# First scan ahead of the second output powers, decayed sample states in the parameter block, last states copied by ScalarE

### Which function is being tuned?

```python
dt = exp(log_dt); ar = exp(lr*dt)*cos(li*dt); ai = exp(lr*dt)*sin(li*dt)      # (64 groups, 64 states)
bu_r, bu_i = einsum('btgh,gph->btgp', u, bbr), einsum('btgh,gph->btgp', u, bbi)
bu_r[:, 0] += ar*h0r - ai*h0i;  bu_i[:, 0] += ar*h0i + ai*h0r                  # state given by the caller
s[t] = a * s[t-1] + bu[t]                                                      # complex scan over t
y = einsum(s_re, c_re) - einsum(s_im, c_im) + d_skip*u
out = gelu(y) @ w_glu_a * sigmoid(gelu(y) @ w_glu_b);  return out, s_re[:, -1], s_im[:, -1]
```

### What does the change do?

(1) The product of the given sample state with the fourth power of the decay is computed in the parameter block (`m.kept`), in front of the modulation, and no longer at the start of the recurrence; its zeros and those of `m.us` are set by GpSimd at the start of the parameter block. (2) `scan(0)` stands ahead of `generate(1)`. (3) The copy of the last states of a half leaves VectorE's scan; ScalarE makes it behind the gelus of the half. (4) TensorE waits for `pq_ready` itself and no longer for a semaphore that VectorE raised after it.

```diff
--- before.py
+++ after.py
@@ -231,7 +231,7 @@
             for n, (dst, value) in enumerate(((m.sct[:], 0.0), (m.ones[:], 1.0 / D), (m.eps[:], LN_EPS),
                                               (relx[32:33, :], NEG), (m.dskipd[:], 0.0),
                                               (signs[0:NP, :], 1.0), (signs[NP:P, :], -1.0),
-                                              (m.few[:, 0, :, :, 0:1], 1.0), (m.few[:, 1, :, :, 0:1], 0.0))):
+                                              (m.us[:, G:], 0.0), (m.kept[:, G:], 0.0), (m.few[:, 0, :, :, 0:1], 1.0), (m.few[:, 1, :, :, 0:1], 0.0))):
                 pool.memset(dst, value).then_inc(relx_set, 1)
                 pool.wait_ge(relx_set, n + 1)
             for out, src in tables:
@@ -474,9 +474,12 @@
             v.sem_inc(ends_used, 1)
             ch(tt(m.bsw[:], m.bsw[:], mix[:], ALU.subtract))
 
+            v.wait_ge(given_out, 15)
+            tt(m.kept[:, 0:G], m.h0s[:, 0, :], m.near[:, 0, :, ST], ALU.mult)
+            ch(tt(m.h0x[:, 0, :], m.h0x[:, 0, :], m.near[:, 1, :, ST], ALU.mult))
+            ch(tt(m.kept[:, 0:G], m.kept[:, 0:G], m.h0x[:, 0, :], ALU.add))
             v.wait_ge(mod_turned, SLOTS)
             v.wait_ge(b_out, 1)
-            v.wait_ge(given_out, 15)
             v.wait_ge(xs_turned, 1)
             bat = lambda j: m.bat[:, j * KT:(j + 1) * KT].rearrange("p (t o) -> p t o", o=1).to_broadcast([P, KT, NC2])
             mod = lambda j: m.ps[:, 7, j * KT * NC2:(j + 1) * KT * NC2].rearrange("p (t b) -> p t b", b=NC2)
@@ -698,8 +701,8 @@
         gy = m.gy
         gys = m.pt[0:NB, ROTC - PT0:NPT - PT0, :].rearrange("o r g -> o (r g)").rearrange("o (b t q) -> o b t q", b=2, t=ST)
         last_state = m.cs[:].rearrange("p n k b -> p (n k b)")
-        held, ss1, sx = sb("held", [P, G + GROUP]), m.h0x[:, 0, :], sb("sx", [P, 2, P])
-        ss, sout = held[:, 0:G], m.sout[:]
+        sx = sb("sx", [P, 2, P])
+        sout = m.sout[:]
 
         ada_in, ada_used, apart_ready = m.ring_in, S("ada_used"), S("apart")
         amod_done = S("amod")
@@ -709,12 +712,12 @@
         u_out, w_out, kb_ready, gelu_out, g_hi, xx_out = (
             S("u_out"), S("w_out"), S("kb"), S("gelu"), S("g_hi"), S("xx_out"))
         gs_out, lo_out = S("gs_out"), S("lo_out")
-        first_w, w_made, v_made, z_used, pq_ready, state_kept, ss_ready, st_copied = (
-            S("first_w"), S("w_made"), S("v_made"), S("z_used"), S("pq"), S("state_kept"), S("ss"), S("st_cp"))
+        first_w, w_made, v_made, pq_ready, state_kept, st_copied = (
+            S("first_w"), S("w_made"), S("v_made"), S("pq"), S("state_kept"), S("st_cp"))
         sx_out, vt_made = [S("sx_out0"), S("sx_out1")], S("vt_made")
         rot_ready, rot_in, zero_ready = S("rot"), [S("rot_in0"), S("rot_in1")], S("zero")
         dve_chain, pool_chain = S("dve"), S("pool")
-        zeros = [(sign[0:NP], 1.0), (sign[NP:P], -1.0), (kb[:, :, 0:(L - 1) * GC], 0.0), (before[:, :, :, 0:1], 0.0), (m.us[:, G:], 0.0), (held[:, G:], 0.0),
+        zeros = [(sign[0:NP], 1.0), (sign[NP:P], -1.0), (kb[:, :, 0:(L - 1) * GC], 0.0), (before[:, :, :, 0:1], 0.0), 
                  (m.hhi[:, :, SEQ + ST:NT].bitcast(F32), 0.0), (m.hlo[:, :, SEQ + ST:NT].bitcast(F32), 0.0)]
         blk = c.enter_context(nc.Block())
 
@@ -927,6 +930,8 @@
                                    Y.rearrange("c (g t h) -> c g t h", h=GC, t=L), ACT.Gelu_apprx_tanh)
                     act.activation(gys[:, i % 2, :, half].rearrange("b t (g h) -> b g t h", h=GC),
                                    YS.rearrange("b (g t h) -> b g t h", h=GC, t=ST), ACT.Gelu_apprx_tanh).then_inc(gelu_out, 1)
+                    act.wait_ge(pq_ready, n)
+                    act.copy(last_state[:, groups(n - 1)], before[:, (n - 1) % 2, :, NCK]).then_inc(state_kept, 1)
             keep_columns()
             act.wait_ge(gs_out, KT)
             act.copy(m.hhi[:, :, SEQ:SEQ + ST], gs[:]).then_inc(gs_out, 1)
@@ -984,7 +989,7 @@
 
                 pe.wait_ge(w_out, n + 1)
                 if n >= 1:
-                    pe.wait_ge(z_used, n)
+                    pe.wait_ge(pq_ready, n)
                 for g in range(HG):
                     pe.matmul(Z[:, g * P:(g + 1) * P], w[:, g, :], u[:, n % 3, g, :], start=True, stop=True)
                 for g in range(HG):
@@ -995,14 +1000,11 @@
                     pe.wait_ge(gelu_out, n - 2)
                 if n >= 5:
                     pe.wait_ge(gs_out, (n - 3) // 2)
-                if n == 0:
-                    pe.wait_ge(zero_ready, len(zeros))
-                    pe.wait_ge(ss_ready, 1)
-                for lhs, rhs in ((us, lambda g: w[:, g, :]), (held, lambda g: m.ident[:])):
+                for lhs, rhs in ((us, lambda g: w[:, g, :]), (m.kept, lambda g: m.ident[:])):
                     for g in range(HG):
                         j = n * HG + g
                         q = pe.matmul(XX[g * GROUP:(g + 1) * GROUP, :], lhs[:, j:j + GROUP], rhs(g),
-                                      start=(lhs is us), stop=(lhs is held))
+                                      start=(lhs is us), stop=(lhs is m.kept))
                 q.then_inc(xx_done, 1)
 
             def outputs(n):
@@ -1116,22 +1118,17 @@
                 v.scalar_tensor_tensor(xm[re], xs[im], -1.0, es[im, b], ALU.mult, ALU.mult)
                 ch(tt(xm[im], xs[re], es[re, b], ALU.mult))
                 tt(dst, dst, xm, ALU.add).then_inc(pq_ready, 1)
-                v.wait_ge(pq_ready, n + 1)
-                v.sem_inc(z_used, 1)
-                v.tensor_copy(last_state[:, groups(n)], before[:, b, :, NCK]).then_inc(state_kept, 1)
 
             for n in range(2):
                 input_powers(tt, ch, n, tg).then_inc(first_w, 1)
                 v.wait_ge(first_w, n + 1)
-            tt(ss, m.h0s[:, 0, :], m.near[:, 0, :, ST], ALU.mult)
-            ch(tt(ss1, ss1, m.near[:, 1, :, ST], ALU.mult))
-            tt(ss, ss, ss1, ALU.add).then_inc(ss_ready, 1)
             generate(0)
-            generate(1)
             for n in range(HALVES):
                 if n >= 4:
                     low_part(n - 4)
                 scan(n)
+                if n == 0:
+                    generate(1)
                 if n + 2 < HALVES:
                     generate(n + 2)
             for j in range(HALVES - 4, HALVES):
@@ -2580,7 +2577,7 @@
                     m.h0s, m.h0x = sb1("h0s", [P, NB, G]), sb1("h0x", [P, NB, G])
                     m.dskip, m.dskipd = sb1("dskip", [GC, G]), sb1("dskipd", [P, G, GC])
                     m.sct, m.fold = sb1("sct", [P, SCT0 + KT * GROUP]), sb1("fold", [P, UB * NC2])
-                    m.spread, m.us = sb1("spread", [P, 2, G]), sb1("us", [P, G + GROUP])
+                    m.spread, m.us, m.kept = sb1("spread", [P, 2, G]), sb1("us", [P, G + GROUP]), sb1("kept", [P, G + GROUP])
                     m.ring, m.xnat = sb1("ring", [P, ADAS, KT * WC]), sb1("xnat", [P, L, P])
                     m.both, m.part = sb1("both", [P, 2, GB // 2, NCK]), sb1("part", [P, GB // 2, NCK])
                     m.gy = sb1("gy", [P, 2, L, P])
```

### What did one profiled run look like?

How to read it: one execution, slowest core, us unless ns; L and a number is a source line. 1 busy time by engine, 2 the same in 40 slices (tenths; PEclk the granted TensorE clock), 3 DMA queues, 4 the chain that set the end, 5 groups by cost and what they waited for, 6 DMA issues and landing times. The chain is left out here.

```text
span 1738.8 us, 26601 instructions; the slowest of 8 cores (1723.9 to 1738.8 us)
## 1 busy us (share of the span) xinstructions
PE 1595.0 (92%) x11217; PEld 1503.8 (86%) x11217; DVE 901.4 (52%) x1451; ACT 421.6 (24%) x656; POOL 558.2 (32%) x398
## 2 busy tenths in 40 slices
PE   4599969999888999999999999999899997788997
PEld 3377768999778999999999999998799995578996
DVE  8689951434669474756575665715731113822002
ACT  3345533111651212212121213022420001500000
POOL 5778602432343332333242423244321212300000
PEclk9699989999989999999999999999999997977887
DMA  9578744232103232323232233210111213359830
GB/s 242 152 204 227 176 118 123 72 85 86 49 25 121 62 109 86 100 92 99 86 101 94 75 96 95 76 61 25 49 49 36 78 61 99 124 162 282 289 114 13
DMA packets 140362, 186.69 MB, mean 107 GB/s; under 512 B 6737, under 2 KB 97201, under 8 KB 140244
## 3 DMA queue, kind: packets, MB, share of 16 engines
q1 hardware_dynamic: 130932, 175.18, 34.1%
q0 software_dynamic: 2032, 6.13, 1.2%
q10 hardware_dynamic: 7280, 3.67, 0.8%
HBM read 170.64 MB, written 1.72 MB: 99 GB/s over the span
## 5 line engine op out<-in xcount | busy, mean ns | idle before, releaser
L1195 PE MATMUL ps<-hhi,first_whi 128*128 128x344 f32 x1344 | 437.9, 326 | 11.6 <-DVE first_wlo L1180 8.6
L1196 PE MATMUL ps<-hhi,first_wlo 128*128 128x344 f32 x1344 | 432.5, 322 | 0.0
L1197 PE MATMUL ps<-hlo,first_whi 128*128 128x344 f32 x1344 | 432.5, 322 | 0.0
L1195 PEld LDWEIGHTS ps<-hhi,first_whi 128*128 128x128 f32 x1344 | 255.9, 190 | 20.7 <-issue 8.9
L1196 PEld LDWEIGHTS ps<-hhi,first_wlo 128*128 128x128 f32 x1344 | 255.4, 190 | 1.2 <-issue 0.7
L1197 PEld LDWEIGHTS ps<-hlo,first_whi 128*128 128x128 f32 x1344 | 255.6, 190 | 0.0
L1195 PE MATMUL ps<-kk,first_whi 128*128 128x344 f32 x768 | 247.8, 323 | 6.9 <-DVE xv L1212 3.6
L1197 PE MATMUL ps<-kk,first_whi 128*128 128x344 f32 x768 | 246.2, 321 | 0.0
L1196 PE MATMUL ps<-kk,first_wlo 128*128 128x344 f32 x768 | 245.0, 319 | 0.0
L1180 POOL TENSOR_TENSOR first_wlo<-first_wraw,first_whi 128x2048 fp32r<-128x2048 f32 x26 | 121.4, 4670 | 250.7 <-ACT first_whi L1174 250.7
L1546 POOL TENSOR_TENSOR kk<-pair,kk 128x344 fp32r<-128x344 f32 x96 | 93.9, 978 | 187.9 <-ACT kk L1608 187.9
(11 more groups left out here) (464 smaller groups left out, 2529.3 us busy)
## 6 DMA issues: line engine op xcount, KB each, us to landing
e_raw<-mlp_w_in SPq DMA_DIRECT2D x32, 1024.0 KB, 14.6
ring<-w_ada_in SPq DMA_DIRECT2D x19, 1024.0 KB, 6.9
wraw<-mlp_w_in SPq DMA_DIRECT2D x16, 1024.0 KB, 5.6
first_wraw<-mlp_w_in SPq DMA_DIRECT2D x16, 1024.0 KB
tail<-w_ada_in SPq DMA_DIRECT2D x24, 512.0 KB, 3.8
mask<-w_ada_in SPq DMA_DIRECT2D x24, 512.0 KB
first_wraw<-w_kv_in SPq DMA_DIRECT2D x6, 1024.0 KB
wada<-w_ada_in SPq DMA_DIRECT2D x5, 1024.0 KB, 15.2
```

Source lines behind the costliest of these rows:

```text
L1195: pe.matmul(out, lhs[0], rhs[0], start=first, stop=False)
L1196: pe.matmul(out, lhs[1], rhs[0], start=False, stop=False)
L1197: return pe.matmul(out, lhs[0], rhs[1], start=False, stop=last)
```

### How fast was the old version?

| | |
|---|---|
| time, median of 3 runs | 1739.68 us (1737.64 to 1759.37) |
| profiled execution, its time / span of the slowest core | 1740.55 us / 1738.8 us |
| busy in the span: PE, DVE, ACT, POOL | 92%, 52%, 24%, 32% |
| busy in 140 to 180 us: PE, DVE, ACT, POOL | 38.78, 37.63, 22.57, 32.09 of 40 us |
| first instruction of the recurrence block (DVE) | 65.58 us |
| the three state operations L1126 to L1128 | from 72.23 us; 1.01, 1.13, 1.26 us |
| L1103 of scans 0, 1, 2, 3, 4 | 80.33, 91.01, 101.19, 110.56, 120.61 us |
| L1103 of scans 5, 6, 7, 8 | 130.45, 140.26, 150.10, 159.90 us |
| L1103 of scans 12, 13, 14, 15 | 199.39, 208.82, 218.23, 227.26 us |
| L1115 of scans 2 and 3, idle before it | 0.25 and 0.63 us |
| GpSimd's first input powers (L748) | 80.28 us |
| GpSimd's last instruction in the parameter block | 61.85 us, takes 1.26 us |
| first matmul of the GLU (L1195), behind the block | 254.10 us |

### What happened to the run time?

Slower: a run takes 0.84% more time than it did.

| | before | after |
|---|---|---|
| median time, 22 runs each | 1739.15 us | 1756.69 us |
| lowest and highest | 1718.30, 1882.17 us | 1737.12, 1778.98 us |
| ratio of the runs that are compared | | 1.0084, 95% interval 1.0048 to 1.012 |
| recurrence, median of 8 cores | 180.16 us | 186.45 us |
| first instruction of the recurrence, median of 8 cores | 66.58 us | 66.85 us |

The change made the kernel slower, by less than 2%. The ratio compares only runs in which neither half of the chip fell behind the other. It grew on every core: from 179.55 to 181.36 us before to 184.16 to 187.81 us after.

A forecast was written before the change was run, and what follows sets the result against it. VectorE was taken to bound the recurrence at 9.82 us a half, with a new ring of about 9.7 us replacing it. Terms -1 +0.8 +1.5 +0.3 gave about +1.5 us on some 1738.7: 1740 us, between 1732 and 1747.

The forecast's parts named there:

- The start gives nothing: Start of the recurrence: first scan comes forward, GpSimd's next input powers move later, scan 1 again starts near 91; no gain.
- scan 0 over 4 us sooner: Start of the recurrence: the three small state operations (3.4 us) leave and the first scan comes forward by over 4 us.
- about 85 us: GpSimd at the start: generating the second powers behind the first scan moves its next input powers from 80.3 to about 85.
- Taking the copy away leaves VectorE about 9.2 us of work.: Recurrence halves: without its 0.5 us copy VectorE has about 9.2 us a half, against 9.82, and no longer binds.
- A new ring closes through the gelus.: Recurrence: states, outputs, gelus, ScalarE's copy, then L1115 to L1118 form a ring of 9.7 us, 10.1 with ScalarE's regrouping.
- the prediction's terms for the ring (-1, +0.8, +1.5): Recurrence: about -1 us over nine halves, +0.8 in the last four halves, +1.5 in scans 2 and 3.
- +1.5 stood for scans 2 and 3: Scans 2 and 3, whose L1115 already waits for the outputs: the copy behind the gelus costs +1.5 us.
- +0.8 stood over four: Last four halves, at 9.4 us each before: the new ring costs +0.8 us.
- -1 us over nine halves: Nine halves with GpSimd busy: ring of 9.7 or 10.1 us against 9.82, nothing won, about -1 us in all.
- +0.3 us in the parameter block.: Parameter block: the three operations lie in front of the modulation and GpSimd, ending the block, shares with them; +0.3 us.
- The sum of +1.5 us: Whole kernel: -1 +0.8 +1.5 +0.3, about +1.5 us over a usual run of some 1738.7 us.
- The range of 1732 to 1747: Whole kernel time in us around a forecast of 1740; within 2% was given 0.98, slower 0.01, faster 0.01.

### Why was the prediction wrong?

The main cause of the slowdown is the new order at the start: with the second output powers behind scan 0, GpSimd's first input powers came 5.8 us later (20.46 us after the block's first instruction for 14.70), scan 1 2.3 us later, and with that order alone undone the recurrence fell from 186.45 to 181.75 us, 4.7 of the 6.3 us that it had grown by. The second cause is the place of the copy: with the copy alone put back on VectorE the recurrence was 183.75 us, 2.7 less. Both undone, it was 178.66 us, 1.5 less than before; that is what the moved products and TensorE's direct wait win. -1.5 + 5.1 + 2.7 is the 6.3 us, with the order taken at its cost beside a copy on VectorE (183.75 - 178.66).

**"The start gives nothing" (0 us).** This is the step that failed most. It let the time saved on VectorE ahead of the first scan pay for GpSimd's later input powers. The prediction had scan 0 over 4 us sooner; it was 3.1 us, and moving the products gave only 0.7 of it (with the products moved and order and copy as before, scan 0 came at 14.04 us after the block's first instruction instead of 14.75), though they had taken 3.4 us. What it left out is that GpSimd and VectorE work on SBUF in turns there: with the products gone, the three operations of the first output powers took 1.49, 1.60 and 1.71 us instead of 0.75, 0.75 and 0.76, since GpSimd was still making rotation tables. So GpSimd's first input powers, put by the prediction at about 85 us on a block that begins at 65.58, 19.4 us in, began 20.46 us in. From there to scan 1 it had about 6 us, and it took 7.2: GpSimd's first operation took 1.66 us instead of 1.11, VectorE stood idle for 4.71 us until GpSimd had made its product for the third half, and the operation that then stood ahead of scan 1 took 1.52 us instead of 0.76. Scan 1, forecast as unmoved, started 2.3 us later than before. Letting GpSimd make its input powers without waiting for the output powers brought scan 1 forward by 1.7 us, and no more, since it then waited for TensorE (1.86 us on one core): the input of the states stands behind rows of the banded kernel that need the second output powers, a second path through the moved work.

The loss didn't end with scan 1: from there to scan 4 it took 31.7 us instead of 29.6 (29.9 with the order undone). A good part of that goes with TensorE's granted clock, a term that the prediction does not have. Between these scans 30 of the 40 cores that ran the new order had a mean of 0.89 and took 31.2 us in the median, against 1 of 24 with the old order, whose other cores had 0.92 to 0.98 and took 28.6 to 30.9 us. What makes up the rest, up to 1 us at like clock, stays open.

**"Taking the copy away leaves VectorE about 9.2 us of work."** This was wrong, and it made the gain of the copy too large. With the copy on ScalarE and out of every wait, a half took 9.77 us, with VectorE idle for no more than 0.4 us of it on seven of the eight cores, in gaps of 0.2 us or less. The copy's 0.5 us had been mostly a wait for GpSimd's last table operation; with the copy gone the next operation of VectorE took 1.39 us instead of 0.75. The gain was 0.07 us a half, against a copy on VectorE (9.83 us).

**"A new ring closes through the gelus."** This was right in mechanism: VectorE waited for ScalarE's copy 13 times, 11.0 us in all, in the slowest core of the profiled execution, and with the same copy ahead of the gelus that wait vanished, and 3.3 us of recurrence with it. The size was off: the prediction's terms for the ring (-1, +0.8, +1.5) make +1.3 us, the copy's move cost 2.7. From scan 1 to scan 4, where +1.5 stood for scans 2 and 3, the copy's place cost 0.6 us (31.7 for 31.2 with the copy on VectorE). The last three halves, for which +0.8 stood over four, took 29.0 us instead of 27.7 with the copy on VectorE; the "-1 us over nine halves" was +0.8 over eight, as halves 4 to 12 took 79.7 us with the copy behind the gelus and 78.9 with it on VectorE, the order being the old one in both.

**"+0.3 us in the parameter block."** Not refuted, but not shown either: the recurrence began at 66.85 us instead of 66.58 in the median of the cores, while the cores of one execution of the kernel before differ by 2.6 us (65.58 to 68.15).

**The range.** The sum of +1.5 us should have been about +6. The range of 1732 to 1747 would have held that; it did not hold the median of 1756.69 us, because it had no term for the long stretches in which TensorE is granted 0.81 of its clock. They move this program's time in steps of about 18 us, between 1718 and 1779 us for most runs of either kernel, and of the three runs that the prediction had seen one was such a step higher (1759.37 us beside 1737.64 and 1739.68). Of the 17.5 us between the medians the recurrence has 6.3; the other 11 go with such stretches, and whether the change has a part in their number stays open.

### What carries over to other kernels?

Before an operation is moved behind another, look for every engine that waits for its result and for what that engine makes next: here GpSimd waited 9.66 us for output powers that had been put behind one scan, and the 3.1 us won ahead of the first scan were more than lost before the second. A copy that gives a buffer free is best put where its data are ready, not where the engine next has time; behind two gelus it made a ring, ahead of them none. And a short operation that takes longer while another engine is busy is a wait in disguise: taking it away hands the wait to its neighbour, so compare the stretch from the operation ahead of it to the one behind it, not its own duration. It happened twice here: a copy of 0.5 us won 0.07 us a half, and three products of 3.4 us brought the first scan 0.7 us forward.

### What did the runs show of the hardware?

A collision of VectorE and GpSimd on SBUF showed in these profiles as longer instructions on either side, not as idle time: 1.39 or 1.72 us for 0.75 on VectorE, 1.66 for 1.11 on GpSimd, even the small copy 0.57 for 0.17. VectorE looked busy throughout and lost 0.6 us a half in one such operation. Giving GpSimd freedom to run ahead made the halves longer, 10.08 us for 9.77.

The granted clock fell to 0.81 in long stretches, mostly of 135 to 163 us, on pairs of cores and not on a die as a whole, and how often they came differed more between sets of runs than between kernels: the kernel before had medians of 1739.15, 1757.16 and 1718.99 us in three sets, the last two on different chips.
